# Merge gate tiles of channel tiles 4 and 5 computed between products of M, value blocks fetched two rows later

### What does this kernel compute?

```python
proj = xn @ w_in      # x (RG-LRU) | z | q | k | v | z_gla | a_lo | gate_logits
xc = causal_conv(x);  h = rg_lru(xc)              # block-diagonal gates r and i, then a scan
y_a = (h * silu(z)) @ w_lru_o
o, S = gla_chunked(q, k, v, decay(a_lo))          # gated linear attention
y_b = (rms(o) * silu(z_gla)) @ w_gla_o
g_a, g_b = split(sigmoid(gate_logits + b_merge))  # the merge gates
y = rms(x + (g_a * y_a + g_b * y_b) @ w_out)
```

### What was edited?

In the order of use and in the order of fetching, the merge gate tiles of channel tiles 4 and 5 leave the third round and come last, behind those of 6 and 7. TensorE computes ga4 and gb4 behind item 3 of M, ga5 and gb5 behind item 4, in banks 1 and 2. ScalarE's merge_gates(4) and (5) move with them. The loop that fetches all tiles up to N_V, and the two row fetches behind it, are as before; the first five value blocks are asked for behind rows 5 to 9 and not 3 to 7.

```diff
-    if _h < HEADS - 1:
+    if _h == 1:
         JOBS += [f"ga{_a}", f"gb{_a}", f"z{_b}", f"x{_b}", f"zg{_b}", f"ga{_b}", f"gb{_b}"]
     else:
-        JOBS += [f"z{_b}", f"x{_b}", f"zg{_b}", f"ga{_a}", f"gb{_a}", f"ga{_b}", f"gb{_b}"]
+        JOBS += [f"z{_b}", f"x{_b}", f"zg{_b}"]
+LATE_GATES = ["ga6", "gb6", "ga7", "gb7", "ga4", "gb4", "ga5", "gb5"]
+JOBS += LATE_GATES
...
-    if _h < HEADS - 1:
+    if _h == 1:
         LOADS += [f"ga{_a}", f"gb{_a}", f"z{_b}", f"zg{_b}", f"K{_h + 1}", f"ga{_b}", f"gb{_b}"]
     else:
-        LOADS += [f"z{_b}", f"zg{_b}", f"ga{_a}", f"gb{_a}", f"ga{_b}", f"gb{_b}"]
+        LOADS += [f"z{_b}", f"zg{_b}"] + [f"K{_h + 1}"] * (_h < HEADS - 1)
+LOADS += LATE_GATES
...
-            return 3 if i == KT - 1 else 7
+            return {KT - 1: 3, 4: 1, 5: 2}.get(i, 7)
...
                 load_rows(j)
-                if 3 <= j <= 6:
-                    load(N_V + j - 3)
-                if j == 7:
-                    load(N_V + 4)
+                if 5 <= j <= 9:
+                    load(N_V + j - 5)
...
+                elif i in (4, 5):
+                    pe.wait_ge(s["r_tanh"], KT)
                 else:
-                    pe.wait_ge(s["r_tanh" if i == KT - 1 else "gate_ok"], i)
+                    pe.wait_ge(s["r_tanh" if i == KT - 1 else "gate_ok"], 4 if i == 6 else i)
...
-                if h < HEADS - 1:
+                if h < 2:
                     ga_tile(i0)
                     gb_tile(i0)
...
-                if h < HEADS - 1:
+                if h < 2:
                     ga_tile(i1)
...
-                    gb_tile(i1)
+                    if h < 2:
+                        gb_tile(i1)
...
             for j in range(2, 2 * PT):
                 m_item(j)
+                if j in (3, 4):
+                    ga_tile(j + 1)
+                    gb_tile(j + 1)
...
-                if h < HEADS - 1:
+                if h == 1:
                     merge_gates(i0)
...
-                    merge_gates(i1)
+                    if h == 1:
+                        merge_gates(i1)
...
             rows_hi(6)
+            merge_gates(4)
             rows_hi(7)
+            merge_gates(5)
             rows_hi(8)
```

More of the change, by code:

```diff
@@ L716, in m_item @@
                         pe.wait_ge(s["r_tanh"], KT)
-                        if m_bank(c + KT // 2) == gate_bank(KT - 1):
+                        if m_bank(c + KT // 2) > 0:
                             pe.wait_ge(s["gate_ok"], KT)
@@ L723, in m_item @@
                         if m_bank(c) == 7:
-                            pe.wait_ge(s["gate_ok"], KT - 1)
+                            pe.wait_ge(s["gate_ok"], 5)
                     cols = slice(c * P, (c + 1) * P)
```

### What did one profiled run look like?

How to read it: one execution, slowest core, us unless ns; L and a number is a source line. 1 busy time by engine, 2 the same in 40 slices (tenths; PEclk the granted TensorE clock), 3 DMA queues, 4 the chain that set the end, 5 groups by cost and what they waited for, 6 DMA issues and landing times.

```text
span 384.1 us, 6567 instructions; the slowest of 8 cores (382.8 to 384.1 us)
## 1 busy us (share of the span) xinstructions
PE 372.1 (97%) x2687; PEld 351.6 (92%) x2687; DVE 262.8 (68%) x431; ACT 204.8 (53%) x262; POOL 81.3 (21%) x51
## 2 busy tenths in 40 slices
PE   6999999999999999999999999999999999999992
PEld 6889999999999999999999999987887878899992
DVE  5878686667848648767749578999998755264213
ACT  3695672279672199662299533788553444300031
POOL 0000213300740201721002710499000002000021
PEclk9999999999999999999999999999999999999998
DMA  7993356116328115337114056385373941998402
GB/s 189 306 323 119 109 130 214 47 64 179 109 46 244 36 40 159 111 79 209 55 25 155 2 122 222 109 199 161 115 193 66 282 151 27 270 327 275 148 2 58
DMA packets 20670, 54.50 MB, mean 142 GB/s; under 512 B 2368, under 2 KB 7360, under 8 KB 20640
## 3 DMA queue, kind: packets, MB, share of 16 engines
q1 hardware_dynamic: 20640, 54.08, 48.2%
HBM read 52.44 MB, written 1.64 MB: 141 GB/s over the span
## 4 chain that ended last, share of the span: by engine, by line
PE 72%; ACT 10%; POOL 5%; DVE 5%; issue 3%; DMA 2%; DVEq 0%; SPq 0%; ACTq 0%; POOLq 0%
PE ps L558 23%; PE ps L526 15%; PE ps L528 14%; PE ps L527 14%; POOL xa L488 3%; POOL rowhl L492 3%; PE ps L610 2%; DMA raw<-in_w_tiles 2%; DVE ti L1441 2%; ACT tr L1024 1%; ACT xcs L1007 1%; ACT L1017 1%; ACT L1047 1%; DVE ti L1430 1%; ACT ti L1017 1%
## 5 line engine op out<-in xcount | busy, mean ns | idle before, releaser
L526 PE MATMUL ps<-xa,whi 128*128 128x344 f32 x288 | 93.2, 324 | 0.0
L528 PE MATMUL ps<-xa,wlo 128*128 128x344 f32 x288 | 92.0, 319 | 0.0
L527 PE MATMUL ps<-xa,whi 128*128 128x344 f32 x288 | 91.9, 319 | 0.0
L558 PE MATMUL ps<-xn,raw 128*128 128x136 f32 x512 | 62.0, 279 | 0.0
L558 PEld LDWEIGHTS ps<-xn,raw 128*128 128x128 f32 x512 | 61.2, 190 | 0.1
L526 PEld LDWEIGHTS ps<-xa,whi 128*128 128x128 f32 x288 | 54.1, 188 | 1.7 <-issue 0.2
L527 PEld LDWEIGHTS ps<-xa,whi 128*128 128x128 f32 x288 | 54.1, 188 | 0.4 <-issue 0.2
L528 PEld LDWEIGHTS ps<-xa,wlo 128*128 128x128 f32 x288 | 54.1, 188 | 0.0
L468 POOL TENSOR_TENSOR wlo<-raw,whi 128x1024 fp32r<-128x1024 f32 x10 | 26.5, 2654 | 113.0 <-ACT whi L919 113.0
L1402 DVE SCALAR_TENSOR_TENSOR xc<-xbuf,vec,xc 128x1024 f32<-128x1024 f32 (+1 forms) x48 | 34.8, 793 | 0.0
L1424 DVE SCALAR_TENSOR_TENSOR tr<-asq_early,tr 128x1032 f32<-128x1032 f32 x6 | 7.4, 1233 | 22.8 <-ACT asq_early L1043 22.8
(11 more groups left out here) (263 smaller groups left out, 764.3 us busy)
## 6 DMA issues: line engine op xcount, KB each, us to landing
raw<-in_w_tiles SPq DMA_DIRECT2D x58, 512.0 KB, 6.6
lraw<-in_w_tiles SPq DMA_DIRECT2D x14, 512.0 KB, 11.0
xraw<-in_x_prefix SPq DMA_DIRECT2D x8, 448.0 KB, 11.9
rowraw<-in_x_rows SPq DMA_DIRECT2D x14, 256.0 KB, 4.2
raw<-in_w_values SPq DMA_DIRECT2D x5, 512.0 KB, 5.4
lraw<-in_w_values SPq DMA_DIRECT2D x3, 512.0 KB, 7.5
graw<-in_w_gates SPq DMA_DIRECT2D x8, 128.0 KB, 2.7
xraw<-in_x_own SPq DMA_DIRECT2D x1, 544.0 KB, 6.1
```

Of the source, the lines that this page charges most:

```text
L526: pe.matmul(dst, wh, mh, start=first, stop=False, skip_group_check=skip)
L527: pe.matmul(dst, wh, ml, start=False, stop=False, skip_group_check=skip)
L528: return pe.matmul(dst, wl, mh, start=False, stop=last, skip_group_check=skip)
L558: ins = pe.matmul(ps[:, bank, c0:c0 + OWN], w[:, k, :], operand[:, k, :], start=k == 0, stop=k == KT - 1)
```

### How fast was the old version?

| what | value |
| --- | --- |
| time, median of 3 runs | 386.1 us (385.98 to 386.2) |
| profiled execution, its own time | 385.89 us |
| its span, slowest core | 384.1 us (cores 382.8 to 384.1) |
| PE busy / PEld busy | 372.1 us (97%) / 351.6 us (92%) |
| DVE, ACT, POOL busy | 262.8, 204.8, 81.3 us |
| granted TensorE clock, all cores | 0.994 to 0.998 |
| chain that ended last | PE 72%, ACT 10%, POOL 5%, DVE 5%, issue 3% |

### What did the forecast say?

The prediction took TensorE, busy for 97% of the span, to bound the kernel. It summed 386.1 - 5.0 + 7.4 - 0.3 + 7.0 = 395.2 us, with a range of 392.0 to 398.0.

### What happened to the run time?

New time over old: 1.0303, so slower.

| | before | after |
| --- | --- | --- |
| time, median of 8 runs | 386.14 us | 398.07 us (397.03 to 398.51) |
| ratio, 95% interval | | 1.0303 (1.0292 to 1.0314) |
| profiled execution, its own time / its span | 385.89 / 384.1 us | 398.51 / 396.7 us |
| granted TensorE clock of the cores | 0.994 to 0.998 | 0.981 to 0.989 |

The change costs 11.9 us. The forecast was 395.2 us with a range of 392.0 to 398.0; the measured median is 0.07 us above its upper end.

The account below looks back on a forecast made before the run.

Parts of the forecast that it names:

- the third round gives back about 5.0 us of the 7.4: Third round: without the four moved tiles TensorE gains about 3.2 us at the i gate, 1.85 from ga5, nothing from gb5.
- the four tiles cost their 7.4 us in M but for 0.3 us: In M: the moved tiles add 7.4 us, hiding only the 0.3 us in all that TensorE waits for GpSimd.
- TensorE waits 7.0 us for the row block: Ahead of item 0 of M: issues 0.4 us, landing 4.2, cast 0.6, remainder on GpSimd 1.5, semaphores some 0.3.
- the term: Within the 7.0 us wait ahead of item 0 of M: the row block's landing, 4.2 us.
- the wait costs its length and no more: At the start of M: the sum holds 7.0 us for the wait and nothing for slower products behind it.
- ScalarE's i_tanh of tile 7, held by the same row, is covered by item 0: Start of M: the late row block delays ScalarE's i_tanh of tile 7 too, but item 0 covers that; no added time.
- nothing is given back behind item 5: Behind item 5 of M: TensorE stays the limit, so none of the lost time is regained.
- the move: Moving four tiles from the third round into M: -5.0 + 7.4 - 0.3 us, priced at 2.1 us.

### Why was the prediction right in kind, and 2.9 us short?

The measured time is 398.07 us against a forecast of 395.2 us, with a range of 392.0 to 398.0 whose upper end it passes by 0.07 us; a slowdown of 11.9 us where 9.1 was forecast.

The main cause is the order of the fetches. In the changed kernel gb5 is the last weight tile ahead of the row fetches in the one queue, and its slot is free only when ga7 has been computed, directly ahead of the first item of M. The row block that this item needs is therefore asked for 0.4 us after TensorE has run out of work. With the rows asked for ahead of the late gate tiles and all else left as changed, the kernel took 387.84 us: 10.2 of the 11.9 us are this. With the rows held until ga7 in the unchanged kernel, it took 394.21 us, 8.3 us more than without, though no tile had moved.

Step by step:

- That the third round gives back about 5.0 us of the 7.4: right in its steps, a little short. The first gate was forecast to come 3.2 us earlier and came 3.2 us earlier, limited by VectorE's gate input (TensorE starts the gate 0.1 us behind it). gb5 had filled a wait for ScalarE's r_tanh, of which 1.21 us now stand open; but its end had reached 0.4 us past that wait, and that was put at nothing. Counted from a product at 154 us, ahead of all that was moved, ga7 starts 5.5 us earlier.
- That the four tiles cost their 7.4 us in M but for 0.3 us: right. They add 6.8 us, 7.2 us of products less the 0.3 us. Together with the step before the sum gave 386.1 - 5.0 + 7.4 - 0.3 = 388.2 us, and the kernel with the rows early measured 387.84 us.
- That TensorE waits 7.0 us for the row block: the mechanism was right, and over the eight cores the idle time is 6.2 to 8.7 us, median 7.3. But the time of the kernel is that of its slowest core, in the profiled execution core 1 with 8.7 us. There 6.3 us pass from the row's issue to its cast where the term took 4.2 us, the median of 14 row fetches that lie between 2.5 and 10.4 us on core 1 of the kernel before. In the changed kernel 512 KB of gb5 are asked for just ahead; in the unchanged kernel with its rows held, where no tile is ahead, it is 2.6 to 4.1 us.
- That the wait costs its length and no more: this is the step that failed. The sum priced the idle time and put the products behind it at their usual length, that is, the clock at nothing. The granted clock fell to 0.50 during the wait, and item 0 ran at 0.43 us for a product and not 0.23; item 0 and the gate behind it lost 2.6 us on core 1 and 1.4 to 2.8 us over the cores. With products of ones in the wait the clock stayed at 1.00, and the same products came 0.23 us apart. The windows' 0.50 and 1.00 are 1.2 and 2.4 GHz. By the Trainium skill, page "TensorE: Matmul & The Clock Gate", section "What's actually happening", the throttled state is the default and activity releases it, by gating the array's clock. The trace agrees: 1.00 while TensorE worked ahead of the wait, 0.50 over the first products behind it (253.5 to 258 us), 1.00 again from 260 us on.
- That ScalarE's i_tanh of tile 7, held by the same row, is covered by item 0: right. On core 1 it ends at 255.2 us, and item 0 runs until 258.9.
- That nothing is given back behind item 5: right. On core 1 the state stage starts 13.4 us late and the end comes 13.2 us late.

In sums: the late fetch was priced at 7.0 us and cost 10.2 in the kernel's time, the move was priced at 2.1 us and cost 1.7 (1.9 against the kernel before of the same set of runs), and 3.2 - 0.4 is the 2.9 us, but for rounding. On core 1 the clock is 2.6 us and the longer wait 1.7 us of what the sum lacked; the other cores lack less of the two together. That the move came out a little cheaper than forecast hid 0.4 us of the miss, and that is luck.

### What carries over to other kernels?

In a queue that issues in program order, a fetch that waits for a slot holds back every fetch behind it, so when tiles are reordered, look for the last one ahead of each unrelated fetch and ask whose use frees its slot. Work moved off a busy engine gives back only what isn't filling a wait there, and costs its full length wherever the engine has no gaps. Price a wait of several us on TensorE with the slow products behind it, not with its length alone. Where the slowest of eight cores sets the time, price a wait for a transfer by its long cases and not by the median.

### What did the runs show of the hardware?

The cast of a 256 KB row block began 2.6 to 4.1 us after the issue of its fetch (eight cores) with nothing asked for just ahead, and 3.7 to 6.3 us after it with one 512 KB fetch ahead in the same queue.

After 8.7 us without a product the granted clock stood at 0.50, and the 12 products behind took 5.26 us and not 2.88; after 7.8 us filled with products of ones it stayed at 1.00. A shorter wait was hardly cheaper: on the cores that stood idle for only 4.7 us in the kernel with the rows held, item 0 and the gate behind it still lost 1.5 to 2.4 us.

A tiny operation can be held for long by another engine. In the changed kernel's third round a copy of three columns on VectorE took 2.34 us, until GpSimd's subtraction beside it, begun 0.16 us earlier, had ended; in the kernel before the same copy came after the subtraction and took 0.17 us (timeline of the changed kernel, core 1):

```profile
180.93 2.34 DVE L1394 COPY xbuf<-vec 128x3 f32<-128x3 f32 x1
...
180.77 2.48 POOL L469 TENSOR_TENSOR wlo<-raw,whi 128x1024 fp32r<-128x1024 f32 x1 [13.30 <-ACT whi L926]
```

By the Trainium skill, page "SBUF — State Buffer", section "Who interferes with whom", VectorE's copies can enter a mode that takes the port pair it shares with GpSimd, and whoever comes second waits for the whole instruction. The trace agrees, as the copy ends at 183.27 and the subtraction at 183.25. It moved VectorE's work by 2.2 us, and TensorE's next wait was for ScalarE, not for this.
